# Expert matrices asked for in two halves in a one-core decoder-layer kernel

### What does this kernel compute?

```python
def hierarchical_moe(h, rg_w, rg_b, re_w, re_b, w_gate, w_up, w_down):
    ...
    glog = (xt @ rg_w).astype(f32) + rg_b.astype(f32)
    gsel = jnp.argmax(glog, axis=-1)
    ...
    top_vals, top_idx = lax.top_k(elog_g, TOP_K)
    ew = jax.nn.softmax(top_vals, axis=-1) * gp
    ...
    def expert_block(args):
        xblk, e = args
        hid = jax.nn.silu(xblk @ w_gate[e]) * (xblk @ w_up[e])
        return hid @ w_down[e]
    ...
```

### Which lines change?

Every unit, but for the first two and unit 4, is asked for in two halves of columns, with runs of 16 KB. TensorE counts a new `half_used` after half of a unit's products and `unit_used` after the last; SyncE waits for each before it asks for the half that goes into that place. The last unit of a group keeps its half and two quarters, and its first half is now asked for earlier. TensorE still waits for the whole of a unit ahead of its first product; that wait now stands behind the other waits of that product. Elsewhere one semaphore takes over the counts of another, to free one for `half_used`.

```diff
-            def uload(i, expert):
+            def uload(i, expert, turn=None):
                 w = (eg, eu, ed)[i % 3][:, bass.ds(expert, 1), :].rearrange("p e n -> p (e n)")
-                if i == UPG - 1:
-                    sp.dma_start(place(i)[:, 0:SLOT], w[:, 0:SLOT]).then_inc(S("place3"), 16)
-                    sp.dma_start(place(i)[:, SLOT:SLOT + 2048], w[:, SLOT:SLOT + 2048]).then_inc(S("last_half"), 16)
-                    sp.dma_start(place(i)[:, SLOT + 2048:EW], w[:, SLOT + 2048:EW]).then_inc(S("last_quarter"), 16)
-                else:
-                    sp.dma_start(place(i), w).then_inc(S(f"place{i % 4}"), 16)
+                for h in range(2):
+                    if turn is not None:
+                        sp.wait_ge(S(("half_used", "unit_used")[h]), turn * UPG + (i - 3))
+                    if i == UPG - 1 and h:
+                        for ev, o in (("last_half", SLOT), ("last_quarter", SLOT + 2048)):
+                            sp.dma_start(place(i)[:, o:o + 2048], w[:, o:o + 2048]).then_inc(S(ev), 16)
+                    else:
+                        sp.dma_start(place(i)[:, SLOT * h:SLOT * h + SLOT], w[:, SLOT * h:SLOT * h + SLOT])\
+                            .then_inc(S(f"place{i % 4}"), 16)
...
             for i in range(5, UPG):
-                sp.wait_ge(S("unit_used"), i - 3)
-                uload(i, i // 3)
+                uload(i, i // 3, 0)
             with sp.Fori(1, GROUPS) as g:
...
                 for i in range(UPG):
-                    sp.wait_ge(S("unit_used"), g * UPG + (i - 3))
-                    uload(i, experts[i // 3])
+                    uload(i, experts[i // 3], g)
...
                     for i in range(4):
+                        if i == 0:
+                            landed(3 * j + 1)
                         last = up_rows(1, j, place(3 * j + 1), i)
-                    last.then_inc(S("unit_used"), 1)
+                        if i % 2:
+                            last.then_inc(S(("half_used", "unit_used")[i // 2]), 1)
...
```

More of the change, by code:

```diff
@@ L1026, in landed @@
                 def landed(i):
-                    more = (i % 4 < 2) + (3 if i % 4 == 0 and not (first and i == 0) else 0)
-                    pe.wait_ge(S(f"place{i % 4}"), g * 48 + 16 * (i // 4 + 1 + more))
+                    more = (2 if i % 4 == 0 and not (first and i == 0) else 0) - (i == UPG - 1)
+                    pe.wait_ge(S(f"place{i % 4}"), g * (80 if i % 4 == 3 else 96) + 16 * (2 * (i // 4) + 2 + more))
                 def gate_rows(j, i):
@@ L1032, in gate_rows @@
                         pe.wait_ge(S("xs_done"), g * 4 + (i + 1))
+                    if i == 0:
+                        landed(3 * j)
                     return up_rows(0, j, place(3 * j), i)
@@ L1039, in experts @@
                     if first and q:
-                        if q == 1:
-                            landed(0)
                         gate_rows(0, q - 1).then_inc(S("g0_rows"), 1)
@@ L1047, in experts @@
                         pe.wait_ge(S("g0_rows"), 4)
+                        pe.sem_inc(S("half_used"), 1)
                         pe.sem_inc(S("unit_used"), 1)
                     else:
-                        landed(3 * j)
                         pe.wait_ge(S("gc_done"), g * 4 + j)
@@ L1061, in experts @@
                         scatter(0, (4, 5, 6, 7))
-                    landed(3 * j + 1)
                     if new:
@@ L1095, in experts @@
                             carried(1, nb, nb)
-                    landed(3 * j + 2)
                     for k in range(4):
+                        if k == 0:
+                            landed(3 * j + 2)
                         if j == GE - 1 and k == 2:
@@ L1105, in experts @@
                                       start=k == 0, stop=k == 3, tile_position=(0, 32 * nb))
-                    last.then_inc(S("unit_used"), 1)
+                        if k % 2:
+                            last.then_inc(S(("half_used", "unit_used")[k // 2]), 1)
             experts(0, True, False)
@@ L1617, in qk_out @@
                 dve.wait_ge(S("qk_rest"), c + 1)
-                v.tensor_tensor(o, ps[:, c % 8, 0:TOK], o, ALU.add).then_inc(S("qk_sum"), 1)
-                dve.wait_ge(S("qk_sum"), c + 1)
+                v.tensor_tensor(o, ps[:, c % 8, 0:TOK], o, ALU.add).then_inc(S("z_sum"), 1)
+                dve.wait_ge(S("z_sum"), 24 + c + 1)
                 if c < 8:
@@ L1629, in lora_mul @@
                 v.tensor_tensor(zs[0:m, t, :], ps[0:m, 4 + t, 0:TOK], zs[0:m, t, :], ALU.add).then_inc(S("z_sum"), 1)
-                dve.wait_ge(S("z_sum"), 24 + t + 1)
+                dve.wait_ge(S("z_sum"), 24 + 10 + t + 1)
                 v.tensor_tensor(zs[0:m, t, :], zs[0:m, t, :], rbc[0:m, :], ALU.mult).then_inc(S("zs_done"), 1)
```

### Where does the old version spend its time?

The page is one execution under the profiler, slowest core; times in us unless marked ns, Lnnn a source line. Parts: engine busy times, 40 slices in busy tenths (PEclk is TensorE's granted clock), DMA queues, the critical chain, the costliest instruction groups (busy, mean ns, idle before and its releaser), DMA issues.

```text
span 1733.4 us, 26074 instructions
## 1 busy us (share of the span) xinstructions
PE 1512.7 (87%) x11424; PEld 903.8 (52%) x11424; DVE 692.5 (40%) x1042; ACT 393.4 (23%) x548; POOL 38.1 (2%) x34
## 2 busy tenths in 40 slices
PE   7999999999999999998987786788876968878776
PEld 6888988455646688885343242333332423333322
DVE  6666553547474666543322232222232322222222
ACT  5554444333142443433000000000000000000001
POOL 1000000001102000000000000000000000000000
PEclk9999999999999999997887888787878887878887
DMA  9654466331130392948999999999999999999993
GB/s 348 236 193 161 140 235 217 114 125 57 58 106 13 125 326 104 381 150 361 422 433 428 426 436 431 432 431 431 432 429 430 434 429 432 432 431 431 431 430 155
DMA packets 80984, 529.28 MB, mean 305 GB/s; under 512 B 7776, under 2 KB 10090, under 8 KB 65290
## 3 DMA queue, kind: packets, MB, share of 16 engines
q1 hardware_dynamic: 76064, 514.50, 72.7%
q0 software_dynamic: 2192, 9.35, 1.5%
q10 hardware_dynamic: 2650, 4.26, 0.6%
HBM read 521.80 MB, written 6.29 MB: 305 GB/s over the span
## 4 chain that ended last, share of the span: by engine, by line
PE 63%; DMA 29%; DVE 4%; ACT 3%; issue 1%; DVEq 0%; SPq 0%; ACTq 0%
DMA ring<-in_expert_w_up 16%; PE ps L914 10%; DMA ring<-in_expert_w_gate 9%; PE ps L1015 8%; PE ps L547 7%; PE ps L1103 6%; PE ps L626 4%; PE ps L1083 4%; PE ps L548 4%; PE ps L608 4%; PE ps L995 4%; DMA arena<-in_expert_w_up 3%; PE ps L510 1%; PE ps L1003 1%; PE ps L817 1%
## 5 line engine op out<-in xcount | busy, mean ns | idle before, releaser
L1981 DVE TENSOR_TENSOR arena<-arena,ps 128x512 f32<-128x512 f32 x248 | 153.8, 682 | 312.5 <-PE ps L1003 312.5
L1015 PE MATMUL ps<-arena 128*32 128x512 f32 x1024 | 147.6, 727 | 84.7 <-DMA arena<-in_expert_w_up 69.8
L547 PE MATMUL ps<-h_both,w_hi 128*128 128x512 f32 x544 | 191.2, 395 | 1.3 <-DVE w_lo L1586 1.3
L1015 PE MATMUL ps<-ring,arena 128*32 128x512 f32 x1024 | 133.1, 667 | 50.6 <-DMA ring<-in_expert_w_up 39.8
L548 PE MATMUL ps<-h_both,w_lo 128*128 128x256 f32 x544 | 153.4, 282 | 0.0
L626 PE MATMUL ps<-ring,arena 128*128 128x512 f32 x320 | 150.5, 606 | 0.7 <-issue 0.7
L1083 PE MATMUL ps<-cst,arena 128*128 128x32 f32 x512 | 125.9, 403 | 15.2 <-ACT arena L1451 15.2
L1083 PEld LDWEIGHTS ps<-cst,arena 128*128 128x128 f32 x512 | 121.9, 328 | 22.8 <-ACT arena L1451 22.8
L1015 PEld LDWEIGHTS ps<-arena 128*32 128x32 f32 x1024 | 34.6, 130 | 187.8 <-issue 82.9
L547 PEld LDWEIGHTS ps<-h_both,w_hi 128*128 128x128 f32 x544 | 103.0, 189 | 24.3 <-DVE w_lo L1586 1.5
L1015 PEld LDWEIGHTS ps<-ring,arena 128*32 128x32 f32 x1024 | 32.9, 120 | 149.7 <-issue 77.0
(11 more groups left out here) (299 smaller groups left out, 1920.9 us busy)
## 6 DMA issues: line engine op xcount, KB each, us to landing
ring<-in_w_in SPq DMA_DIRECT2D x34, 2048.0 KB, 7.9
ring<-in_expert_w_down SPq DMA_DIRECT2D x16, 4096.0 KB, 33.5
ring<-in_expert_w_gate SPq DMA_DIRECT2D x16, 4096.0 KB, 30.1
arena<-in_expert_w_gate SPq DMA_DIRECT2D x15, 4096.0 KB, 29.7
arena<-in_expert_w_up SPq DMA_DIRECT2D x15, 4096.0 KB, 30.0
ring<-in_expert_w_up SPq DMA_DIRECT2D x15, 4096.0 KB, 35.2
arena<-in_expert_w_down SPq DMA_DIRECT2D x8, 4096.0 KB, 32.7
ring<-in_w_out SPq DMA_DIRECT2D x8, 2048.0 KB, 8.3
```

Of the source, the lines that this page charges most:

```text
L547: mm(out, hi[:, 128 * n:128 * n + 128], both(k), start=start and n == 0, stop=False)
L1015: last = mm(ps[32 * c:32 * c + 32, bank, :], XS[:, k, 32 * j:32 * j + 32], w[:, HID * k:HID * k + HID], start=i == 0, stop=i == 3, tile_po ...
L1981: last = v.tensor_tensor(xs, xs, ps[:, banks[nb], :], ALU.add)
```

### How long did it take before?

| | |
|---|---|
| three runs | 1737.25, 1738.81, 1739.97 us |
| median | 1738.81 us |
| the profiled execution | 1735.62 us, span 1733.4 us |
| TensorE busy | 1512.7 us (87% of the span) |
| VectorE busy | 692.5 us (40%) |
| ScalarE busy | 393.4 us (23%) |
| moved by DMA | 529.28 MB, 305 GB/s over the span |
| chain that ended last | PE 63%, DMA 29%, DVE 4%, ACT 3% |

### What happened to the run time?

New time over old: 1.0034, so close to no change.

The changed kernel takes 1744.43 us (median) against 1737.53 us for the kernel before, measured beside it: a ratio of 1.0034, with a 95% interval of 1.0024 to 1.0044. That is about 5.9 us more (0.0034 x 1737.5). The ratio leaves out one of the 20 executions of the changed kernel, which took 7547.18 us; the two medians are 6.9 us apart.

A forecast was written before the change was run, and what follows sets the result against it. The prediction took the DMA engines to set the pace from about 880 us to the end of the experts (share 1.00 at 431 GB/s). It summed 1738.8 - 2.5 + 5.5 to about 1741.5 us, range 1735.5 to 1746.5 us.

The forecast's parts named there:

- No gain in the steady stage: Steady stage of the experts: a half released 2 to 3 us earlier only waits longer in line, so no gain.
- A single gain at the start of the experts: Start of the experts, where the line of requests runs dry: at most about 2.5 us come back, once.
- two dips in the rate: Start of the experts: two 10 us stretches at 356 and 397 GB/s instead of 431, 1.7 and 0.8 us of transfer missing.
- The first dip: Stretch at 356 GB/s: unit 6 is asked for only at 822.94 us; its first half would come about 2 us earlier.
- The price of the cut: All newly split units: 85 more transfers at 0.065 us each cost 5.5 us as an estimate.
- The sum: Whole kernel: 1738.8 - 2.5 + 5.5 = about 1741.5 us, within 0.2% and leaning to slower.
- the likeliest case: Whole kernel: a change within 0.2%, given a chance of 0.5.
- The strongest case against it: Newly split units: the first cut, 32 KB to 16 KB runs, costs all 0.13 us; 11 us, about 1747 us in all.

### Why the prediction came close, and where it erred

**The cause.** The changed kernel is slower by 0.34% because 85 of the 96 matrices now come in 16 KB runs instead of 32 KB, in a stage in which nothing but the DMA rate sets the pace. With the matrices still asked for in one transfer each, but in two runs of 16 KB (the weights land in another order, so for timing alone), and with no earlier release, the kernel took 1745.34 us against 1737.32 for the kernel before, and a group of twelve matrices 117.52 us instead of 116.71; the changed kernel takes 117.56. With four runs of 8 KB the group took 119.20 us, three times the loss. A run costs an engine about 9.4 ns, and a matrix in 16 KB runs has eight more for each of the 16 engines, 0.075 us; the changed kernel shows 0.077 us for a matrix that is cut anew, 6.6 us if all 85 pay it.

**No gain in the steady stage: right.** The prediction read from a DMA share of 1.00 at 431 GB/s, and from landings about three transfers behind their requests, that an earlier request would only wait longer. With the halves kept and the early release alone undone, a group took 117.59 us instead of 117.56, and a matrix landed 35.37 us after the product that frees its place instead of 35.35, although its first half was asked for 1.7 us earlier with the release.

**A single gain at the start of the experts: not shown.** It was put at 2.5 us at most, for the earlier request, from two dips in the rate. The first dip, where the third expert's gate matrix was asked for late, did close: 415 GB/s with the early release, 391 with the halves kept and the release undone. The first 100 us brought 0.6 MB more, 1.4 us of transfer. But the time saved can't be put down to the release. Counted from the request for the second expert's up matrix, the eighth expert's up matrix landed after 193.01 us in the changed kernel, 193.03 with the release undone, and 192.88 in the kernel before. Nineteen matrices were cut anew by then, which at 0.077 us each would lose 1.5 us; only 0.1 to 0.2 us were lost, with the early release and without it. Where the rest went was not tested; a price that falls into idle time of the engines would explain it.

**The price of the cut: right to a fifth, under the wrong name.** The prediction took the one matrix in each group that was already split, read 0.13 us from its group's halves, divided it by its two extra transfers, and charged 0.065 us to each of 85 new transfers, 5.5 us in all. Measured, an extra transfer by itself costs at most some 0.006 us when others stand in line with it: that is the difference between two kernels with the same runs and one or two transfers a matrix. The 0.13 us belonged to the runs: that matrix, in a half and two quarters, has 24 runs an engine where an uncut one has 8, and 16 x 9.4 ns = 0.15 us. The number came out near by luck: that matrix has two extra transfers and 16 extra runs, the new cut adds one and eight, so a price shared out by transfers comes to the same as one shared out by runs.

**The sum.** It was 1738.8 - 2.5 + 5.5, which is 1741.8 us and was given as 1741.5; the kernel took 1744.43, inside the range of 1735.5 to 1746.5. But the likeliest case, a change within 0.2%, did not come: + 3.0 us were forecast and + 5.9 measured (4.2 to 7.6), because the cut was dearer and the gain smaller than supposed. The two profiles account for it. Counted from the request for the second expert's up matrix, the last expert's up matrix of a group landed 0.1 us later than before in the second group (193.01 against 192.88) and 4.4 us later in the seventh (780.83 against 776.43), by 0.85 us a group. In the last group it was 5.9 us later (899.91 against 893.99). That group takes 1.5 us more than the pace in the changed kernel (119.08 us) and 0.85 in the kernel before (117.56 over 116.71). In the kernel with one transfer of two 16 KB runs it takes 118.92 us, 1.4 over the pace, so these 0.7 us come with the cut, too. What costs them there was not tried.

**The strongest case against it** was that the first cut, from 32 to 16 KB, costs all of the 0.13 us. It costs 0.077, and the cut to 8 KB costs the same for each run more.

**What stays open** is where in the path the 9.4 ns arise. The pieces of a matrix read in another order had the same price, and the records show it in the run itself (1226 ns for two runs, 1215 for one); whether the engine or the memory spends it, no run tells apart.

The Trainium skill bears on this in the page "DMA: Bandwidth & Descriptors". In the section "Anatomy of one DMA" it puts a fixed cost of about 2 us on a transfer issued from GpSimd. The transfers here are issued from SyncE, and no run times one alone; with others in line an extra one added no more than 0.006 us to a group's pace.

### What carries over to other kernels?

Where the DMA engines' share is 1.00 in every window and landings lie several transfers behind their requests, as here, an earlier request buys nothing, and whatever cuts the runs shorter costs at once: price it as (extra runs for each engine) x (ns for a run, from the medians of two sizes in the same trace) x (how often). A split for earlier requests can pay only where a window shows the engines idle, so it could be kept to those transfers, here the first few matrices; that was not tried. To tell runs from transfers, make one change without the other, and compare the pace of a repeated group rather than whole times.

### What did the runs show that was not expected?

A transfer that writes partitions 0 to 63 and then one that writes 64 to 127, from one queue, moves 211 GB/s where 128-partition transfers with runs of the same 32 KB move 431, and the kernel went from 1737.32 to 2630.68 us. The busy share of the engines stayed at 1.00, so the share alone doesn't say that a stage is at its best rate. The Trainium skill states in the page "SBUF — State Buffer", section "Door 1: The DMA port swizzle", that partitions 0 to 63 reach 8 of the 16 ports. The trace agrees, with 2520 ns for a run of 32 KB instead of 1215.

The pace of a group repeats closely from one group to the next in the chain of waits, in the changed kernel within 0.03 us (117.55 to 117.58) and with the early release undone within 0.08 (117.54 to 117.62), while whole times scatter over several us. Effects of a few tenths of a us a group can so be read from one trace.
